# Expert routing and expert stage of a one-layer hybrid model kernel: order of stores, gathers and weight loads, shorter one-hot lists, and the SwiGLU gate by ScalarE's Silu

### What is the reference?

```python
def rms_norm(x, gain):
    xf = x.astype(jnp.float32)
    y = xf * lax.rsqrt(jnp.mean(xf * xf, axis=-1, keepdims=True) + EPS)
    return (y * gain.astype(jnp.float32)).astype(x.dtype)

def hier_moe(x, w_rg, b_rg, w_re, b_re, w_g, w_u, w_d):
    """Top-1 expert group, then top-2 experts inside it; SwiGLU experts."""
    ...
    g_logits = (xt @ w_rg).astype(f32) + b_rg.astype(f32)
    g_prob = jax.nn.softmax(g_logits, axis=-1)
    g_sel = jnp.argmax(g_logits, axis=-1)
    g_w = jnp.take_along_axis(g_prob, g_sel[:, None], axis=-1)
    e_logits = ((xt @ w_re).astype(f32) + b_re.astype(f32)).reshape(-1, MOE_GROUPS, MOE_EXPERTS_PER_GROUP)
    e_in = jnp.take_along_axis(e_logits, g_sel[:, None, None], axis=1)[:, 0]
    top_v, top_i = lax.top_k(e_in, MOE_TOPK)
    top_w = jax.nn.softmax(top_v, axis=-1) * g_w
    ...
    for e in range(N_EXPERTS):
        h = jax.nn.silu(xt @ w_g[e]) * (xt @ w_u[e])
        out = out + gates[:, e:e + 1] * (h @ w_d[e]).astype(f32)
    return out.astype(x.dtype).reshape(bsz, T, Dm)

def reference(...):
    h = x
    for l in range(DEPTH):
        xn = rms_norm(h, norm1[l])
        h = h + mixer_block(xn, ...)
        h = h + hier_moe(rms_norm(h, norm2[l]), ...)
    return rms_norm(h, norm_f)
```

### What does the change do?

- The scaled tokens are written by ACT (three tiles) and DVE (the fourth). The loads of chunks 8 and 9, which stood before the four stores, now come after the first gather has landed and after the transposes of the second; chunk 15 still follows the stores.
- The gathers of experts 0 and 1 go to two buffers, each as soon as its list is known, and ahead of the branch that asks whether all lists fit in 96. The Sqrt table is loaded by a dummy activation ahead of the last step of the output projection.
- The one-hots of the first two experts are made one expert at a time (128 columns a token tile, 96 of them written), straight from the ranks in PSUM; those of all experts are written for 96 places and made inside the expert stage, at its first chunk. The token number less 1024 is told, so the column of ones and its arithmetic fall away; two compares of the ranking become one with a table.
- One more chunk is split ahead of the expert stage (`PRE`), the six others of the first buffers as before; the clock-keeping products ahead of it (`WARM`) are 6 and not 12.
- The gate is `silu(g)` by one activation and one DVE operation, where it was `tanh(g/2)`, then `(tanh + 1) * g`, then the product with `u`.

```diff
@@ -49,10 +49,11 @@
 LOOK = 5
-WARM = 12
+WARM = 6
+PRE = 1
 NEAR = 2
 SPLIT_AT = {1: (0,), 2: (1,), 3: (2,), 5: (3, 4)}
-NOWHERE = 65536
+NOWHERE = 2 * T
 SKEW = 16
...
@@ -376,12 +378,22 @@
+        onehot_near = view(39820, NT, P // 2).bitcast(F16)
...
             kind, e, hf = STEPS[c]
-            if e + 1 < NE and hf and kind == ("u" if e < NEAR else "g"):
+            if c == 0:
+                return 1
+            if c == STEPS.index(("d", 0, 0)):
+                return 2
+            if NEAR <= e < NE - 1 and hf and kind == "g":
                 return e + 1
...
+        def x_gathered(e):
+            return xg[1] if e == 1 else xg[0]
...
@@ -415,8 +431,12 @@
-            return (onehot[:, t, :].rearrange("p (c e) -> p c e", e=NE), slots.rearrange("p (c e) -> p c e", e=NE),
-                    rank[:, t, :].unsqueeze(1).to_broadcast([P, P, NE]))
+            return (onehot[:, t, 0:CAP, :], slots[:, 0:CAP, :], rank[:, t, :].unsqueeze(1).to_broadcast([P, CAP, NE]))
+        def near_views(e):
+            return (onehot_near[:, :, 0:CAP], places16.unsqueeze(1).to_broadcast([P, NT, CAP]),
+                    ps[5][:, 0:NT * NE].rearrange("p (t e) -> p t e", e=NE)[:, :, e].unsqueeze(2).to_broadcast([P, NT, CAP]))
...
@@ -510,23 +530,26 @@
                 stage_load(c)
-                if c == READY + FIRST - 2:
-                    sp_.wait_ge(S("out_full"), KD)
-                    for j in (READY - 2, READY - 1):
-                        stage_load(j)
-            for t in range(NT):
-                sp_.wait_ge(S("x2_ready"), t + 1)
+            for t in (NT - 1, *range(NT - 1)):
+                if t == NT - 1:
+                    sp_.wait_ge(S("rstd2_ready"), 2)
+                else:
+                    sp_.wait_ge(S("x2_ready"), t + 1)
                 sp_.dma_start(x2_rows[t * P:(t + 1) * P, :], xs[:, t, :]).then_inc(S("x2_stored"), 16)
+            sp_.wait_ge(S("xg_landed"), 16)
+            stage_load(READY - 2)
             sp_.wait_ge(S("path_known"), 1)
...
             with sp_.If(fit):
-                for c in range(READY + FIRST, len(STEPS)):
+                sp_.wait_ge(S("x2_stored"), 16 * NT)
+                stage_load(READY + FIRST)
+                sp_.wait_ge(S("xgT_full"), 4)
+                stage_load(READY - 1)
+                for c in range(READY + FIRST + 1, len(STEPS)):
                     if splits_ahead(c):
                         sp_.wait_ge(S("split_done"), splits_ahead(c))
-                    elif c == READY + FIRST:
-                        sp_.wait_ge(S("x2_stored"), 16 * NT)
                     else:
-                        sp_.wait_ge(S("token_full"), 2)
+                        sp_.wait_ge(S("token_full"), NEAR + 1)
                     stage_load(c)
...
@@ -599,15 +622,30 @@
             pool.wait_ge(S("merge_done"), NBR * EARLY_M)
...
+            pool.wait_ge(S("out_full"), KD)
+            for v in xg:
+                pool.memset(v, 0.0).then_inc(S("pool_step"), 1)
+            pool.wait_ge(S("pool_step"), 5)
+            pool.wait_ge(S("x2_ready"), NT - 1)
+            pool.wait_ge(S("rstd2_ready"), 2)
+            pool.memset(onehot[:, :, CAP:, :].rearrange("p t c e -> p t (c e)"), 0.0).then_inc(S("pool_step"), 1)
+            def gather_rows(e):
+                pool.indirect_dma_start(out=x_gathered(e)[0:CAP, :], out_offset=None, in_=x2_rows,
+                                        in_offset=bass.IndirectOffsetOnAxis(ap=token_of[0:CAP, e:e + 1], axis=0),
+                                        bounds_check=T - 1, oob_is_err=False).then_inc(S("xg1_landed" if e == 1 else "xg_landed"), 16)
+            pool.wait_ge(S("token_read"), 1)
             pool.wait_ge(S("x2_stored"), 16 * NT)
+            gather_rows(0)
+            pool.wait_ge(S("token_read"), 2)
+            gather_rows(1)
             pool.wait_ge(S("path_known"), 1)
...
             with pool.If(fit):
-                for n in range(ROUTED + 3):
+                for n in range(NEAR, ROUTED + 3):
                     if n == 4:
...
@@ -924,6 +958,8 @@
                                    ).then_inc(S("ssq_ready"), 1)
+                if m == KD - 2:
+                    link(act.activation(stat[:, 2, 0:1], ones[:, 0:1], ACT.Sqrt))
                 if m >= 2:
...
@@ -938,9 +974,12 @@
             act.wait_ge(S("rstd2_ready"), 1)
-            for t in range(NT):
+            for t in range(NT - 1):
                 act.activation(xs[:, t, :], hg[:, t, :], ACT.Copy, scale=stat[:, 3, t:t + 1]).then_inc(S("x2_ready"), 1)
+            act.wait_ge(S("hgT_used"), KD)
+            for i in range(FIRST, FIRST + PRE):
+                split(i)
             act.wait_ge(S("rt_sub"), 1)
...
@@ -975,11 +1014,13 @@
                 for c, (kind, e, hf) in enumerate(STEPS):
+                    if FIRST + PRE <= c + LOOK < CUT:
+                        split(c + LOOK)
                     if kind == "g" and hf:
...
                             act.wait_ge(S("h_ready"), e)
-                        act.activation(sgr, ps[2 * (e % 2)][:, 0:KH * CAP], ACT.Tanh, scale=0.5 / WSCALE).then_inc(S("sg_ready"), 1)
+                        act.activation(sgr, ps[2 * (e % 2)][:, 0:KH * CAP], ACT.Silu, scale=1.0 / WSCALE).then_inc(S("sg_ready"), 1)
                         if e == NE - 1:
...
@@ -1373,38 +1414,43 @@
             for t in range(NT):
-                last = pe.matmul(ps[5][:, NT * NE:(NT + 1) * NE], allones, sel16[:, t, :], start=(t == 0), stop=(t == NT - 1))
+                last = pe.matmul(ps[6][:, 0:NE], allones, sel16[:, t, :], start=(t == 0), stop=(t == NT - 1))
             last.then_inc(S("rank_full"), 1)
-            pe.wait_ge(S("onehot_ready"), 1)
             for e in range(NEAR):
+                pe.wait_ge(S("onehot_ready"), e + 1)
                 for t in range(NT):
-                    last = pe.matmul(ps[7][:, 2 * e:2 * e + 2], onehot_near[:, t, :, e], told[:, t, 0:2, e],
+                    last = pe.matmul(near_token(e), onehot_near[:, t, :], told[:, t, 0:1, e],
                                      start=(t == 0), stop=(t == NT - 1))
-            last.then_inc(S("token_full"), 1)
+                last.then_inc(S("token_full"), 1)
             pe.wait_ge(S("path_known"), 1)
...
                 def all_tokens():
-                    pe.wait_ge(S("onehot_ready"), 2 + NT)
+                    pe.wait_ge(S("onehot_ready"), NEAR + NT + 1)
+                    pe.wait_ge(S("pool_step"), 6)
                     for e in range(NE):
                         for t in range(NT):
-                            last = pe.matmul(ps[4][:, 5 * e:5 * e + 5], onehot[:, t, :].rearrange("p (c e) -> p e c", e=NE)[:, e, :],
+                            last = pe.matmul(ps[4][:, 4 * e:4 * e + 4], onehot[:, t, :, e],
                                              told[:, t, :, e], start=(t == 0), stop=(t == NT - 1))
...
                 def x_transposes(e):
-                    pe.wait_ge(S("xg_landed"), 16 * (e + 1))
+                    if e == 1:
+                        pe.wait_ge(S("xg1_landed"), 16)
+                    else:
+                        pe.wait_ge(S("xg_landed"), 16 * max(e, 1))
                     if e == 0:
-                        pe.wait_ge(S("token_read"), 1)
+                        pe.wait_ge(S("token_read"), NEAR)
                     else:
...
                         for k in range(4):
-                            last = pe.transpose(ps[6 + j][:, k * CAP:(k + 1) * CAP], xg[0:CAP, 4 * P * j + k:4 * P * (j + 1):4],
+                            last = pe.transpose(ps[6 + j][:, k * CAP:(k + 1) * CAP], x_gathered(e)[0:CAP, 4 * P * j + k:4 * P * (j + 1):4],
                                                 ident[0:CAP, 0:CAP])
...
@@ -1902,26 +1950,25 @@
             sig("rstd2_ready", dve.reciprocal(stat[:, 3, :], stat[:, 2, :]))
+            tell("rstd2_ready", ts(xs[:, NT - 1, :], hg[:, NT - 1, :], stat[:, 3, NT - 1:NT], None, ALU.mult))
...
             other, own = v.unsqueeze(2).to_broadcast(wide), v.unsqueeze(3).to_broadcast(wide)
-            ahead, tied = (beat[:, j, :, :].rearrange("p n (i j) -> p n i j", j=EPG) for j in range(2))
+            ahead, lead = (beat[:, j, :, :].rearrange("p n (i j) -> p n i j", j=EPG) for j in range(2))
             link(tt(rlog[:, :, :], ps[6][:, 0:NT * nr].rearrange("p (t n) -> p t n", n=nr),
...
-            link(tt(tied, other, own, ALU.is_ge))
-            link(tt(ahead, other, own, ALU.is_gt))
-            link(tt(tied, tied, lower.rearrange("p (i j) -> p i j", j=EPG).unsqueeze(1).to_broadcast(wide), ALU.mult))
-            link(tt(ahead, ahead, tied, ALU.max))
+            link(tt(lead, other, own, ALU.subtract))
+            link(tt(ahead, lead, beaten_by.rearrange("p (i j) -> p i j", j=EPG).unsqueeze(1).to_broadcast(wide), ALU.is_ge))
             link(dve.tensor_reduce(place[:, 0, :, :, :].rearrange("p t g e -> p (t g) e"), ahead, axis=AX.X, op=ALU.add))
-            link(ts(place[:, 1, :, :, :], place[:, 0, :, :, :], 0.5, None, ALU.is_lt))
```

(144 more changed lines are left out.)

35 lines of the change are left out of this document (14 added, 21 removed).

### What does the profiler show before the change?

The page is one execution under the profiler, slowest core; times in us unless marked ns, Lnnn a source line. Parts: engine busy times, 40 slices in busy tenths (PEclk is TensorE's granted clock), DMA queues, the critical chain, the costliest instruction groups (busy, mean ns, idle before and its releaser), DMA issues.

```text
span 909.1 us, 19485 instructions
## 1 busy us (share of the span) xinstructions
PE 838.4 (92%) x8314; PEld 556.0 (61%) x8314; DVE 660.1 (73%) x934; ACT 475.4 (52%) x678; POOL 88.0 (10%) x90
## 2 busy tenths in 40 slices
PE   5999999999999998999999999939899989988882
PEld 4444784845856554444444469919788678777651
DVE  4759599799756787444435355566799999998987
ACT  5433673322666654232332335534778878788742
POOL 8000000002000000000000000010222313122000
PEclk9999999999999999999999999957999999999996
DMA  9732023434961115934234254465899999999972
GB/s 243 176 93 70 2 71 94 116 94 116 229 183 36 42 39 171 352 105 128 85 107 118 79 148 182 153 254 198 324 356 395 400 379 402 386 384 373 379 285 96
DMA packets 122641, 178.29 MB, mean 196 GB/s; under 512 B 13373, under 2 KB 98677, under 8 KB 114358
## 3 DMA queue, kind: packets, MB, share of 16 engines
q1 hardware_dynamic: 116272, 162.76, 52.5%
q0 software_dynamic: 6000, 13.67, 5.7%
q10 hardware_dynamic: 278, 0.56, 0.2%
HBM read 170.73 MB, written 14.39 MB: 204 GB/s over the span
## 4 chain that ended last, share of the span: by engine, by line
PE 62%; DVE 14%; DMA 13%; ACT 7%; issue 4%; POOLq 0%; ACTq 0%; POOL 0%; SPq 0%; DVEq 0%
PE bank L1044 19%; PE bank L1046 18%; PE bank L1045 18%; DVE arena L1887 5%; DMA arena<-in_moe_wu 3%; DMA arena<-in_moe_wd 3%; DMA arena<-x_rows,token_of 3%; ACT arena L914 2%; PE bank L1162 1%; PE bank L1275 1%; DVE arena L2002 1%; DMA arena<-y_rows 1%; DMA x_rows<-arena 1%; ACT arena L999 1%; DMA y_rows<-arena,row_of 1%
## 5 line engine op out<-in xcount | busy, mean ns | idle before, releaser
L1045 PE MATMUL bank<-arena 128*128 128x96 f16 (+4 forms) x2488 | 527.7, 258 | 0.0
L1044 PE MATMUL bank<-arena 128*128 128x128 f16 (+6 forms) x1976 | 456.7, 271 | 16.2 <-DVE arena L1887 6.5
L1046 PE MATMUL bank<-arena 128*128 128x128 f16 (+6 forms) x1976 | 455.5, 270 | 0.0
L1045 PEld LDWEIGHTS bank<-arena 128*128 128x128 f16 (+1 forms) x2488 | 248.7, 100 | 66.5 <-issue 0.7
L1044 PEld LDWEIGHTS bank<-arena 128*128 128x128 f16 (+2 forms) x1976 | 197.0, 100 | 110.4 <-issue 24.2
L1046 PEld LDWEIGHTS bank<-arena 128*128 128x128 f16 (+2 forms) x1976 | 196.4, 100 | 77.3 <-issue 0.7
L1887 DVE SCALAR_TENSOR_TENSOR arena<-arena 128x2048 f16<-128x2048 f32 x94 | 213.1, 2287 | 33.0 <-ACT arena L914 32.9
L914 ACT ACTIVATE arena<-arena 128x2048 f16<-128x2048 f32 x94 | 176.0, 1907 | 15.1 <-DMA arena<-in_moe_wu 7.6
L663 ACT ACTIVATE arena<-arena 128x1024 f16<-128x1024 f32 (+1 forms) x91 | 91.4, 1008 | 101.8 <-PE bank L1046 68.5
L1581 DVE SCALAR_TENSOR_TENSOR arena<-arena 128x1024 f16<-128x1024 f32 (+1 forms) x91 | 104.2, 1162 | 12.2 <-ACT arena L663 10.9
L1044 PE MATMUL bank<-beat,arena 128*128 128x96 f16 x512 | 72.1, 213 | 4.1 <-DVE arena L1887 4.0
(11 more groups left out here) (293 smaller groups left out, 770.8 us busy)
## 6 DMA issues: line engine op xcount, KB each, us to landing
arena<-in_moe_wg SPq DMA_DIRECT2D x32, 1024.0 KB, 18.0
arena<-in_moe_wu SPq DMA_DIRECT2D x32, 1024.0 KB, 19.6
arena<-in_moe_wd SPq DMA_DIRECT2D x32, 1024.0 KB, 20.0
arena<-in_w_gate SPq DMA_DIRECT2D x32, 512.0 KB, 3.8
arena<-in_w_in SPq DMA_DIRECT2D x31, 512.0 KB, 3.8
arena<-in_w_branch SPq DMA_DIRECT2D x32, 192.0 KB, 3.4
y_rows<-in_c_tab SPq DMA_DIRECT2D x4, 1024.0 KB, 11.3
arena<-in_w_out SPq DMA_DIRECT2D x8, 512.0 KB, 3.9
```

The source lines that it names most:

```text
L1044: pe.matmul(outb, lhs[0], rhs[0], start=first, stop=False, skip_group_check=True)
L1045: pe.matmul(outb, lhs[0], rhs[1], start=False, stop=False, skip_group_check=True)
L1046: return pe.matmul(outb, lhs[1], rhs[0], start=False, stop=last_, skip_group_check=True)
```

### How fast was the old version?

| | |
|---|---|
| median of 3 runs | 911.13 us (908.81 to 913.01) |
| the profiled execution: its own time, its span | 911.01 us, 909.1 us |
| PE busy | 838.4 us (92%) |
| PE weight loads busy | 556.0 us (61%) |
| DVE busy | 660.1 us (73%) |
| ACT busy | 475.4 us (52%) |
| POOL busy | 88.0 us (10%) |
| DMA moved | 178.29 MB, mean 196 GB/s |
| mean granted TensorE clock | 0.97 |

### Did it help?

The kernel now needs 1.1% less time.

The changed kernel takes 900.98 us (median of 4 runs, 897.8 to 902.21) against 910.44 us for the kernel before (4 runs, 908.81 to 913.01): ratio 0.9886, 95% interval 0.9864 to 0.9908, which is 9.5 us less. It lies inside the predicted range of 891 to 906, 2 us above the 899 that were named. The profiled execution took 902.21 us, with a span of 900.4 us.

The account below looks back on a forecast made before the run. The prediction took a serial chain to bound the time before the first expert product, and full DMA and DVE the expert stage. Gains of 8.5 + 2 + 1.5 = 12 us gave 899 us, range 891 to 906.

Parts of the forecast that it names:

- Shorter chain to the first product: Between the norm and the first expert product: shortening the serial chain brings that product some 8.5 us forward.
- The Sqrt table: On the chain before the first expert product: the table load comes off, 1.3 us.
- the fourth tile on DVE: On the chain before the first expert product: one of four token tiles leaves ACT, 1.1 us.
- branch: On the chain before the first expert product: about 1 of the 2.2 us of branch and issue comes off.
- The stores: On the chain, behind the last tile: without weight chunks alongside 2.7 us come off, and up to another 1.5.
- The gather: On the chain, ahead of the first product: it now meets no chunk, so about 1 of 4.59 us comes off.
- The deferred chunks fit in idle time of DMA: At 613 to 625 us: the deferred 3 MB, 8 us, fit in DMA's idle time, so the early start is kept.
- Half of PE's wait for gathers: In the expert stage: half of PE's 5.6 us of waits for gathers, with the low clock behind it, gives 1.5 us.
- 2 us for the DVE operation and the split ahead: In the expert stage: 8.2 us of DVE work removed and one split moved ahead count only 2 us; DMA is full.
- The rival, that the deferred 3 MB eat the early start: Expert stage: DMA alone sets the end, one-hots starve the first chunks, no early start left: 913 us; no separate chance given.

### Why the time came out as predicted, and which steps did not hold

**The cause.** The weight loads no longer travel with the four stores and the first two gathers, and the second gather no longer waits for the first one's transposes. With just this group undone and the rest of the change kept, the kernel took 911.7 us, 1.0006 of the kernel before (0.999 to 1.0022): without the group, the rest of the change gains nothing. That does not make the group worth all of the 9.5 us by itself. The run kept the new order of the splits, in which the split of chunk 6 stands behind the second expert's rows and so behind the second gather, and in the kernel before it did not; the group undone together with that order was not run. The loads moved alone in the old kernel gave 4.2 us (0.9954, 0.9936 to 0.9972). The other parts pay on top: put back alone in the changed kernel, the old order of the splits without the one split ahead cost 3.1 us (904.0 us), and the tanh gate 1.5 to 2.5 us (902.5 us, an interval that overlaps the changed kernel's).

**How the early start reaches the end.** The times of splits and landings in this paragraph count from the end of DVE's split of chunk 4, the last common point ahead of the routing. Chunk 93 is the last of the experts' chunks that is split. In 680 to 720 us DMA has a share of 1.02 both before and after; it is full. What it can still save is the time in which it has nothing to do because the buffers are full, until splits free them. The split of chunk 6 is done at 42.5 us before, and at 34.8 after; in the first 80 us DMA moved 20.0 MB before and 24.4 after. From there to the landing of chunk 93 it moved 382 GB/s before and 383 after, so the 4.4 MB are 11.5 us, and the chunk landed 12.2 us earlier. That DMA sets the end was tested by itself: with 5.8 MB less to load and the same instructions, the last split chunk landed 12.6 us earlier and the kernel took 893.3 us (one run), 7.7 less.

**Point by point.**

- *Shorter chain to the first product, 8.5 us.* Measured 5.5 us in the trace (613.64 to 608.11 us), 6.6 us once the 1.0 us by which the profiled run started late is taken off, and 8.5 and 8.8 us in two profiled runs with the same code up to there. So this step held within the spread of single executions. The Sqrt table (1.3 us; the sum of squares' root was ready 1.4 us earlier), the fourth tile on DVE (1.1) and 0.9 us of branch came out as said. The stores were to give 2.7 us and up to 1.5 more: behind the last issue they took 8.19 us before and 5.95 after, 2.2 less, and 4.06 in the two other runs, 4.1 less (8.19 less 5.4 is 2.8 and not 2.7; the terms add up to 8.6). The gather was mis-sized: alone it took 4.28 us against 4.59, 0.3 and not 1 us, so most of its time is its own. Another 0.6 us that was not in the sum came from between the gather's landing and the first product.
- *The table load.* The Trainium skill, "ScalarE: Activation LUTs", section "What ACT_TABLE_LOAD costs", gives about 1283 ns for the load and about 1380 ns of drain for a switch. The trace agrees on the first (1.28 us) and shows no second: the activation before had ended 0.02 us ahead of the load, and the next began 0.01 us behind it.
- *The deferred chunks fit in idle time of DMA, so the start is kept.* It held, and the reason was too weak. The lead grew: 6.6 us at the first product, 12.2 us at the landing of chunk 93. With the splits in the old order it did not grow (8.8 us at the first product, 6.7 at the landing), so the growth comes with the new order and the one split ahead. And that order pays only if the second gather is early, which the prediction did not count: it went out at 613.27 us before and 603.04 after, and the second expert's rows stand ahead of the split of chunk 6 on ACT in the new order. In the changed kernel with its loads before the stores again and one gather buffer, letting the first gather travel alone but the second behind two chunks gave 911.3 us, no faster than the kernel before, though the first product was 4 us earlier than when the first gather stood behind two chunks (911.7 us).
- *Half of PE's wait for gathers, 1.5 us.* Wrong in sign: behind 625 us the wait went from 5.6 to 11.9 us. The new order of the splits is the reason, and not the gate: with the tanh gate put back the wait was 11.3 us, with the splits in the old order 4.9. PE's waits for DVE's splits go the other way, from 10.4 us to 4.1, and 12.1 with the old order. So PE waits as long as before, for something else. PE's waits from 625 to 909 us (what waited, for what: us, times, longest) before, after (two lines), with tanh, and with the old order (two lines):

```profile
PE bank L1044 <- DVE arena L1887: 10.4, 19, 1.6
...
PE bank L1453 <- DMA arena<-x_rows,token_of: 11.9, 5, 5.3
...
PE bank L1085 <- DVE arena L1935: 4.1, 6, 1.3
...
PE bank L1453 <- DMA arena<-x_rows,token_of: 11.3, 5, 7.3
...
PE bank L1085 <- DVE arena L1935: 12.1, 19, 1.7
PE bank L1453 <- DMA arena<-x_rows,token_of: 4.9, 2, 2.5
```

- *2 us for the DVE operation and the split ahead, since DMA is full.* The gate alone measured 1.5 to 2.5 us, though Silu adds a table load of 1.28 us on ACT that the prediction left out, and the order of the splits with the split ahead another 3.1. So this term was small by about 3 us, which made up for the gather and PE's waits.
- *Not foreseen: a loss in the tail.* From the landing of chunk 93 to the end it is 40.7 us after and 38.3 before; with the splits in the old order it is 37.7. A split now stands ahead of the low half of an expert's hidden rows, and waits for its chunk. In the changed kernel's timeline ACT's split has waited 3.00 us for its chunk, DVE's split comes behind it, then the low half (L2045), and then PE, which has waited 4.04 us:

```profile
839.06 1.91 ACT L948 ACTIVATE arena<-arena 128x2048 f16<-128x2048 f32 x1 [3.00 <-DMA arena<-in_moe_wd]
...
841.00 2.29 DVE L1935 SCALAR_TENSOR_TENSOR arena<-arena 128x2048 f16<-128x2048 f32 x1 [2.15 <-ACT arena L948]
843.21 0.55 DVE L2045 TENSOR_TENSOR arena<-arena 128x384 f16<-128x384 f32 x1
...
844.54 0.63 PE L1085 MATMUL bank<-arena 128*96 128x512 f16 x1 [4.04 <-DVE arena L2045]
```

  Two windows (length of the window, busy us of PE, PEld, DVE, ACT, POOL, then PEclk, DMA share, GB/s) show PE standing still:

```profile
841.00:844.00 3.00, 0.00 (x0) 0.00 (x0) 3.00 (x3) 2.82 (x4) 0.00 (x0) 0.64 0.98 393
844.00:847.00 3.00, 2.46 (x6) 1.26 (x7) 2.69 (x2) 2.75 (x3) 1.53 (x1) 0.50 0.98 393
```

  PE idles through the first window, and in the second the granted clock is 0.50, the 1.2 GHz level.

So the sum of 12 us against 9.5 measured was about right by some luck, with terms that erred both ways: the gather and the waits of PE too kind, the splits too small, the second gather and the tail left out. The rival, that the deferred 3 MB eat the early start, needed DMA to be busy all through; it idled, its share from 613 to 625 us being 0.29.

What stays open: how much the second gather's buffer is worth by itself, in the presence of the moved loads, was not tried; nor was the group undone together with the old order of the splits, nor the split ahead without that order, nor each of the smaller parts (the table, the tile, the shorter lists, fewer clock-keeping products) alone.

### What carries over to other kernels?

When a stage is bound by a prefetch through a fixed set of buffers, find the first release of a buffer that waits for the serial stretch ahead of it, and count the time up to that release and the next ones, not to the first product. A small transfer on the serial path should find the queues empty: move the bulk loads issued just ahead of it behind it, and check each later small transfer too, since freeing only the first one may give nothing (911.3 us here). Work that can wait for data (a split of a chunk still in flight) should not stand in program order ahead of work that another engine needs now.

### What was not expected of the hardware?

- An indirect gather of 96 rows of 4 KB took 3.9 to 4.4 us with no weight chunk on its way (one gather in each of eight runs), 4.59 with one chunk of 1 MB issued 2.2 us ahead of it, and 7.1, 8.2 and 8.8 us with two or three chunks just ahead, though it is issued by another engine, and through another queue (q0, where the chunks are in q1). The Trainium skill, "DMA: Bandwidth & Descriptors", section "Queues, rings and completion order", says that each DMA engine goes round the queues that have work, a packet at a time. The run with three chunks ahead agrees with it: the gather was issued 1.1 us behind the third chunk and landed at 617.23 us, 1.3 us before that chunk. With two chunks ahead it landed 0.2 and 0.4 us behind the second.
- Four stores of 512 KB landed 3.4 to 6.0 us behind the last issue with no chunk on its way, and 8.19 (before), 11.04 and 11.06 us with three chunks of 1 MB issued 3 to 6 us ahead of the first store.
- Four profiled runs with the same code had their stores landed 5.95, 5.94, 4.06 and 4.06 us behind the last issue. In the first two a packet of 16 KB of the instruction queue (q8), 0.93 us long, began at 597.4 and 597.0 us, while the last store was on its way; in the other two none was moved during the stores. That it is the cause was not tested.
- Of 5.8 MB taken from a DMA at a share of 1.01 to 1.02, 12.6 us showed in the last landing and 7.7 us in the time: the next limit lay close.
